# Routed experts: blocks copied out of one packed gather, in place of a gather product for each pair of groups

### What is the reference?

```python
def hier_moe(h, w_grp, b_grp, w_exp, b_exp, w_gate, w_up, w_down):
    ...
    pg = jax.nn.softmax((t @ w_grp).astype(jnp.float32) + b_grp, axis=-1)
    p_top, grp = lax.top_k(pg, 1)
    ...
    val, idx = lax.top_k(le_sel, MOE_TOP_K)
    wts = jax.nn.softmax(val, axis=-1) * p_top
    eid = grp * MOE_EXPERTS_PER_GROUP + idx
    combine = jnp.sum(jax.nn.one_hot(eid, MOE_EXPERTS, dtype=jnp.float32) * wts[..., None], axis=1)
    y = jnp.zeros_like(t)
    for gi in range(MOE_GROUPS):
        sl = slice(gi * MOE_EXPERTS_PER_GROUP, (gi + 1) * MOE_EXPERTS_PER_GROUP)
        a = jax.nn.silu(jnp.einsum('td,edh->teh', t, w_gate[sl])) * jnp.einsum('td,edh->teh', t, w_up[sl])
        a = a * combine[:, sl, None].astype(a.dtype)
        y = y + jnp.einsum('teh,ehd->td', a, w_down[sl]).astype(t.dtype)
    return y.reshape(B, S, D)
```

### What does the change do?

Each routed layer gathers all 512 pairs at once, packed in order of expert, in four halves of 8 products ahead of the first gate and up (two parts of 256 pairs by two halves of the 1024 features). ScalarE brings them into one packed tile. The blocks of a group are then copied by ScalarE from the packed tile to one of two block tiles, four copies for each group (eight smaller ones for group 0), each from a place that it loads into a register; for group 1 on, this is done behind the SiLU of the group before. The gathers inside the groups, their 0/1 matrices and their evacuations are gone; the routing chain on VectorE computes each pair's place in the packed order and each block's first place.

```diff
+PACKED = TOPK * T
...
+        packed = both[:, 0:4096].rearrange("p (k s) -> p k s", k=C)
+        packed_from = bass.AP(packed.tensor, packed.offset, [list(packed.ap[0]), [PACKED, C], [1, PACKED + BLK]])
+        xblk = [hT[:, 4 * b:4 * b + 4, :].rearrange("p c t -> p (c t)").rearrange("p (k s) -> p k s", k=C) for b in range(2)]
+        Dk = [Dp[:, :, :], kT[:, 1:3, :]]
...
+        E1_HALVES = 4
+        E1_DISPATCHES = 2
+        E1_MOVES = E1_LATER + 2
...
+                mmul(ps[:, 4, 99:131], rt_countB, K("before")[0:32, 0:32], start=True, stop=True)
...
+                mmul(ps[0:1, 4, 256:256 + E1_PLACES], K("ones")[0:32, 0:1], rt_cmp, start=True, stop=True)
+                mmul(ps[0:1, 4, 400:400 + E1_PLACES], rt_shift, rt_done, start=True, stop=True)\
...
-                def gather_first(half, bank):
+                def gather_half(p, half, bank):
                     for k in range(4 * half, 4 * half + 4):
                         for tt in range(TT):
-                            last = mmul(ps[:, bank, P * (k % 4):P * (k % 4) + P], h_tokk[:, tt, k, :],
-                                        D0[:, tt, :], start=(tt == 0), stop=(tt == 1))
+                            last = mmul(ps[:, bank + k % 4 // 2, T * (k % 2):T * (k % 2) + T], h_tokk[:, tt, k, :],
+                                        Dk[p][:, tt, :], start=(tt == 0), stop=(tt == 1))
                     last.then_inc(S("e1_xg_mm"), 1)
 
-                def gather_half(p, half, bank):
-                    if half == 0:
-                        pe.wait_ge(S("e1_D"), E1_DISPATCHES * m + p + 2)
-                    n = pair_slots(p)
-                    for k in range(4 * half, 4 * half + 4):
-                        for tt in range(TT):
-                            last = mmul(ps[:, bank + k % 4 // 2, T * (k % 2):T * (k % 2) + n], h_tokk[:, tt, k, :],
-                                        Dp[:, tt, 0:n], start=(tt == 0), stop=(tt == 1))
-                    last.then_inc(S("e1_xg_mm"), 1)
-
                 def gate_up(g):
-                    xs = xpair[(g - 1) // 2 % 2 if g else 1]
-                    s0 = P * ((g - 1) % 2) if g else 0
-                    pe.wait_ge(S("e1_xg_ready"), x0 + (min(g + 3, E1_HALVES) if g else 1))
+                    pe.wait_ge(S("e1_xs"), E1_MOVES * m + (g + 2 if g else 1))
                     for a in range(2):
...
                             if g == 0 and a == 0 and k == 4:
-                                pe.wait_ge(S("e1_xg_ready"), x0 + 2)
+                                pe.wait_ge(S("e1_xs"), E1_MOVES * m + 2)
                             for j in range(4):
-                                last = mmul(ps[32 * j:32 * j + 32, a, 0:ff], xs[:, k, s0 + 32 * j:s0 + 32 * j + 32],
+                                last = mmul(ps[32 * j:32 * j + 32, a, 0:ff], xblk[g % 2][:, k, 32 * j:32 * j + 32],
                                             w[j][:, ff * k:ff * k + ff], start=(k == 0), stop=(k == C - 1))
                                 if k == C - 1:
                                     last.then_inc(S("slot_used"), 1)
...
-                gather_first(1, 6)
+                gather_half(0, 0, 0)
+                pe.wait_ge(S("e1_D"), E1_DISPATCHES * m + 2)
+                gather_half(1, 0, 2)
+                gather_half(0, 1, 6)
+                pe.wait_ge(S("e1_xg_ready"), x0 + 2)
+                gather_half(1, 1, 2)
...
                         last.then_inc(S("lr_mm"), 1)
-                        gather_half(0, 0, 4)
                     if g:
                         scatter(g - 1)
                     hidden_T(g)
-                    if (at := e1_gather_at(g)) is not None:
-                        gather_half(*at, 0)
                     down(g)
                 scatter(E1_GROUPS - 1)
...
-                def gathered_first(half, bank):
-                    act.wait_ge(S("e1_xg_mm"), x0 + half + 1)
-                    for c in range(4):
-                        by, add = gathered_gain(m, 4 * half + c)
-                        last = func(xpair[1][:, 4 * half + c, 0:P], ps[:, bank, P * c:P * c + P],
-                                    ACT.Identity, scale=by, bias=add)
-                    last.then_inc(S("e1_xg_ready"), 1)
-
                 def gathered(p, half, bank):
-                    act.wait_ge(S("e1_xg_mm"), x0 + 2 * p + half + 3)
-                    n = pair_slots(p)
+                    act.wait_ge(S("e1_xg_mm"), x0 + 2 * half + p + 1)
                     for c in range(4):
                         k = 4 * half + c
                         by, add = gathered_gain(m, k)
-                        last = func(xpair[p % 2][:, k, 0:n], ps[:, bank + c // 2, T * (c % 2):T * (c % 2) + n],
+                        last = func(packed[:, k, T * p:T * p + T], ps[:, bank + c // 2, T * (c % 2):T * (c % 2) + T],
                                     ACT.Identity, scale=by, bias=add)
                     last.then_inc(S("e1_xg_ready"), 1)
 
-                gathered_first(0, 0)
-                gathered_first(1, 6)
+                def blocks(g):
+
+                    for j in range(4):
+                        q = E1_LATER * j + g - 1
+                        at = act.value_load(ids[0:1, 2, q:q + 1], min_val=0, max_val=PACKED)
+                        last = func(xblk[g % 2][:, :, 32 * j:32 * j + 32], packed_from[:, :, bass.ds(at, BLK)], ACT.Copy)
+                    last.then_inc(S("e1_xs"), 1)
+
+                for half in range(2):
+                    if half:
+                        act.wait_ge(S("e1_xs"), E1_MOVES * m + 1)
+                    gathered(0, half, (0, 6)[half])
+                    gathered(1, half, 2)
+                    act.wait_ge(S("e1_xg_ready"), x0 + 2 * half + 2)
+                    act.wait_ge(S("fixed_ready"), m + 1)
+                    for j in range(4):
+                        at = act.value_load(fixed_at[0:1, j:j + 1], min_val=0, max_val=PACKED)
+                        last = func(xblk[0][:, 4 * half:4 * half + 4, 32 * j:32 * j + 32],
+                                    packed_from[:, 4 * half:4 * half + 4, bass.ds(at, BLK)], ACT.Copy)
+                    last.then_inc(S("e1_xs"), 1)
                 for g in range(E1_GROUPS):
                     act.wait_ge(S("slot_used"), n0 + 12 * g + 4)
                     func(sg[:, 0:ff], ps[:, 0, 0:ff], ACT.Silu).then_inc(S("e1_sg"), 1)
                     if g == 0:
                         act.wait_ge(S("lr_mm"), m + 1)
                         func(sqb[:, :], psf(2, 2), ACT.Copy).then_inc(S("lr_ready"), 1)
-                        gathered(0, 0, 4)
-                    if (at := e1_gather_at(g)) is not None:
-                        gathered(*at, 0)
+                        act.wait_ge(S("ids_ready"), m + 1)
+                    if g + 1 < E1_GROUPS:
+                        blocks(g + 1)
                     act.wait_ge(S("slot_used"), n0 + 12 * g + 12)
                     for h in range(2):
                         func(Yg[:, 512 * h:512 * h + 512], ps[:, 6 + h, :], ACT.Copy).then_inc(S(f"e1_Y{h}"), 1)
...
                                      K("bump").rearrange("p (o n) -> p o n", o=1).to_broadcast([P, TT, E1]), ALU.add))
                 link(V.tensor_tensor(rt_at, rt_rank, K("first").rearrange("p (o n) -> p o n", o=1)
...
-                link(V.tensor_copy(rt_base, ps[:, 4, 64:99]))
+                link(V.tensor_copy(rt_base, ps[:, 4, 64:131]))
+                link(V.tensor_tensor(rt_end, rt_base[0:32, 34:35], rt_nblk, ALU.add))
+                V.tensor_scalar(rt_done, iota[0:32, 0:E1_PLACES], rt_end, None, ALU.is_ge)
                 V.tensor_scalar(rt_cmp, iota[0:32, 0:E1_PLACES], rt_base[0:32, 34:35], None, ALU.is_ge)\
                     .then_inc(S("blocks_ready"), 1)
+                link(V.tensor_tensor(rt_pr, rt_le,
+                                     rt_base[:, 35:67].rearrange("p (o n) -> p o n", o=1).to_broadcast([P, TT, E1]), ALU.add))
+                for a in range(2):
+                    last = V.tensor_tensor(rt_ohat[:, a, :, :], rt_oh[:, a, :, :], rt_pr, ALU.mult)
+                link(last)
+                link(V.tensor_reduce(rt_pos.rearrange("p (b a) -> p b a", b=2), rt_ohat, AX, ALU.add))
+                link(V.tensor_tensor(Lp[:, :, :, :].rearrange("p b a n -> p (b a) n"),
+                                     rt_pos.rearrange("p (b o) -> p b o", o=1).to_broadcast([P, 2 * TT, 4]),
+                                     K("chunk").rearrange("p (o n) -> p o n", o=1).to_broadcast([P, 2 * TT, 4]),
+                                     ALU.subtract))
+                V.tensor_copy(fixed_at[0:1, :], rt_base[0:1, 35:67:8]).then_inc(S("fixed_ready"), 1)
+                dispatch1(0)
...
-                link(V.tensor_tensor(Lp[:, :, :, :].rearrange("p b a n -> p (b a) n"),
...
+                link(V.scalar_tensor_tensor(rt_count, iota[0:1, 0:E1_PLACES], float(BLK), ps[0:1, 4, 400:400 + E1_PLACES],
+                                            ALU.mult, ALU.add))
```

(91 more changed lines are left out.)

### What does the profiler show before the change?

How to read it: one execution, slowest core, us unless ns; L and a number is a source line. 1 busy time by engine, 2 the same in 40 slices (tenths; PEclk the granted TensorE clock), 3 DMA queues, 4 the chain that set the end, 5 groups by cost and what they waited for, 6 DMA issues and landing times.

```text
span 2132.1 us, 31488 instructions
## 1 busy us (share of the span) xinstructions
PE 1752.3 (82%) x13449; PEld 1097.5 (51%) x13449; DVE 442.5 (21%) x1076; ACT 400.3 (19%) x937; POOL 0.6 (0%) x5
## 2 busy tenths in 40 slices
PE   7989998999999989899996575656899986665556
PEld 5868665667576655587852131211577541322213
DVE  3343211123633111125210010000143200100002
ACT  3041211123523111234111000000232310000001
POOL 0000000000000000000000000000000000000000
PEclk9999999999999999999998787786899988878878
DMA  9878899987538999953599999999927699999997
GB/s 358 275 271 318 339 406 391 365 245 244 204 147 322 366 399 383 309 177 121 221 408 420 421 421 422 421 422 421 369 85 268 265 412 421 420 422 422 421 422 296
DMA packets 186898, 716.28 MB, mean 336 GB/s; under 512 B 28636, under 2 KB 96136, under 8 KB 117768
## 3 DMA queue, kind: packets, MB, share of 16 engines
q1 hardware_dynamic: 186044, 713.75, 85.4%
q10 hardware_dynamic: 716, 0.53, 0.1%
HBM read 826.43 MB, written 1.05 MB: 388 GB/s over the span
## 4 chain that ended last, share of the span: by engine, by line
PE 54%; DMA 35%; DVE 4%; SPq 3%; ACT 2%; issue 1%; DVEq 0%
DMA ring<-in_w 28%; PE ps L1043 20%; PE ps L1512 6%; PE ps L1421 6%; DMA ring<-in_moe_w_up 5%; PE ps L1449 3%; PE ps L1431 3%; PE ps L1563 2%; PE ps L1405 2%; PE ps L1020 2%; PE ps L1188 1%; SPq L849 1%; DMA ring<-in_ada_w 1%; PE ps L1109 1%; SPq L915 1%
## 5 line engine op out<-in xcount | busy, mean ns | idle before, releaser
L1512 PE MATMUL ps<-ring,ptb 128*32 128x512 f32 x1904 | 302.7, 790 | 193.5 <-DMA ring<-in_w 181.2
L1512 PEld LDWEIGHTS ps<-ring,ptb 128*32 128x32 f32 x1904 | 79.9, 139 | 402.0 <-issue 387.7
L1563 PE MATMUL ps<-ring,pb 128*32 128x512 f32 x1024 | 150.4, 735 | 70.4 <-DMA ring<-in_w 69.0
L1043 PE MATMUL ps<-xT,ring 128*128 128x256 f32 (+2 forms) x640 | 137.4, 383 | 0.8 <-ACT xT L1863 0.5
L1563 PEld LDWEIGHTS ps<-ring,pb 128*32 128x32 f32 x1024 | 39.9, 131 | 173.1 <-issue 167.6
L1043 PEld LDWEIGHTS ps<-xT,ring 128*128 128x128 f32 (+2 forms) x640 | 113.9, 185 | 25.1 <-issue 8.4
L1043 PE MATMUL ps<-hT,ring 128*128 128x256 f32 x544 | 121.7, 387 | 1.5 <-ACT hT L1865 1.5
L2678 DVE TENSOR_TENSOR kT<-pb,ps 128x1024 f32<-128x1024 f32 x8 | 9.8, 1221 | 509.9 <-ACT pb L2068 509.9
L1043 PEld LDWEIGHTS ps<-hT,ring 128*128 128x128 f32 x544 | 105.5, 195 | 16.9 <-issue 1.9
L1421 PE MATMUL ps<-ring,vt 128*32 128x256 f32 x1536 | 92.2, 398 | 17.6 <-DMA ring<-in_moe_w_up 14.9
L1421 PE MATMUL ps<-ring,yT 128*32 128x256 f32 x1536 | 91.5, 397 | 10.8 <-DMA ring<-in_moe_w_up 10.8
(11 more groups left out here) (497 smaller groups left out, 1959.1 us busy)
## 6 DMA issues: line engine op xcount, KB each, us to landing
ring<-in_w SPq DMA_DIRECT2D x358, 1024.0 KB
ring<-in_moe_w_gate SPq DMA_DIRECT2D x96, 1024.0 KB
ring<-in_moe_w_up SPq DMA_DIRECT2D x96, 1024.0 KB
ring<-in_moe_w_down SPq DMA_DIRECT2D x96, 1024.0 KB
ring<-in_ada_w SPq DMA_DIRECT2D x48, 1024.0 KB
ring<-in_diff_w_in SPq DMA_DIRECT2D x12, 1024.0 KB
ring<-in_w_o SPq DMA_DIRECT2D x8, 1024.0 KB
ring<-in_ple_gate_w SPq DMA_DIRECT2D x8, 1024.0 KB
```

Source lines behind the costliest of these rows:

```text
L1043: last = mmul(o, l, r, start=start, stop=stop)
L1512: last = mmul(ps[32 * j:32 * j + 32, 2 * a + h, :], xg[:, k, 32 * j:32 * j + 32], w[j][2 * k2 + h], start=(k == 0), stop=(k == C - 1))
L1563: last = mmul(ps[32 * j:32 * j + 32, 6 + h, :], hidT2[:, c, 32 * j:32 * j + 32], w[j][2 * c2 + h], start=(c == 0), stop=(c == C - 1))
```

### How fast was the old version?

| | before |
|---|---|
| median of 3 runs | 2137.41 us (2127.37 to 2139.05) |
| span of the profiled execution | 2132.1 us |
| busy share of the span | PE 82%, DVE 21%, ACT 19% |
| chain that ended last | PE 54%, DMA 35% |
| PE, group gathers, both layers (L1405) | 80.2 us busy, 384 records |
| PE, gather of group 0, both layers (L1395) | 7.5 us busy, 64 records |
| layer 0, DMA share, slices of 10 us from 210 to 450 us | 0.61 0.51 1.01 0.97 1.01 1.02 1.01 0.93 1.01 1.02 1.01 0.77 0.99 1.01 1.01 1.01 1.02 1.01 1.01 0.96 0.90 0.42 0.59 0.95 |
| layer 1, DMA share, slices of 10 us from 650 to 890 us | 0.16 0.98 0.96 0.96 0.99 0.99 0.78 0.99 0.95 1.02 1.01 0.88 1.01 1.01 0.95 0.68 1.01 1.01 1.02 1.02 0.97 0.37 1.00 |

### What did the forecast say?

Weight loads were taken to set the pace for most of the routed layers. Later release less returns gave +3.5 and +3.7 us, together about +7, plus perhaps 2 for VectorE: 2146 us, 8 times in 10 between 2123 and 2165.

### What happened to the run time?

Run time stayed within half a per cent, up by 0.46%.

| | before | after |
|---|---|---|
| median of 11 runs | 2131.62 us (2127.37 to 2139.05) | 2142.27 us (2138.85 to 2147.24) |
| after to before | | 1.0046, 95% interval 1.0033 to 1.0059 |
| span of the profiled execution | 2132.1 us | 2145.5 us |
| layer 0, from the statistics ahead of the routing to the first sum into the residual | 252.9 us | 260.4 us |
| layer 1, the same | 254.5 us | 257.5 us |

The changed kernel is slower by 10 us, about half a per cent. The two routed layers together are 10.4 us longer in the traces, so the loss lies there. The profiled execution of the changed kernel is the slowest of its 11, and the rest of its longer span (3 us) lies behind the routed layers, where the change only moves tiles and constants.

A forecast was written before the change was run, and what follows sets the result against it.

The forecast's parts named there:

- late start: Ahead of group 0 in each routed layer: longer gather, last evacuation and copies release the first slots about 13 us later.
- 2 us for VectorE: Routing on VectorE: its longer work was said to add perhaps 2 us to the time.
- two of its classes: Outcome classes for the whole kernel: within 0.5%, chance 0.37; slower by over 0.5%, chance 0.43.
- What comes back from the loads: Slices under the DMA ceiling, where loads waited for TensorE: 4 us back in layer 0, 8 us in layer 1.
- What comes back in the tail behind the last awaited load: Layer ends: gathers removed, less a copy of some 0.5 us left open; 5.5 us back in layer 0, 1.3 in layer 1.
- The way to the other side: Groups paced more by TensorE: half of 38 us per layer comes back, 2125 us; no own chance, faster by over 0.5% 0.2.

### Why was the prediction right in time and mechanism, and which terms were off?

The main cause of the slower time is the later start of the weight loads: with the packed gather ahead of the first products, the first ring slot is released 15.4 us later in layer 0 and 16.1 us later in layer 1, counted in each layer from the statistics of the normalisation ahead of its routing. The same delay put into the kernel before (products without use ahead of group 0) cost 34.5 us: TensorE waited for loads as long as without it (26.4 against 27.0 us), so nothing of it was made good. The rest of the change, above all the gathers taken out of the groups, gives back about two thirds of that, and 10 us are left.

- **The time.** Forecast were 2146 us from a base of 2137 us, 9 us more; measured were 2142.3 against 2131.6 us, 10.7 us more. The direction and the mechanism, a late release against what the loads give back, held in the runs: with group 0's own gather back ahead of its products, and the packed gather behind its gate and up, the release returned to within 0.8 us of before, and the time was level with before (0.9974 to 1.0009). That the sum came so close is in part luck. For both layers it put 28 us of late start (13 us each, and 2 us for VectorE) against 18.8 us that come back; measured were 31.5 against 21.1 us, both larger. By layers it said 3.5 and 3.7 us longer, and 7.4 and 3.0 us were measured. And 0.5% slower is the border between two of its classes: slower by more had the chance 0.43, and 0.46% was measured (0.33 to 0.59%).
- **The late start was under-sized: 13 us said, 15.4 and 16.1 us measured.** The forecast took 10.3 us for the longer gather and 2.6 us for the last evacuation and copies behind it. In layer 1 the gathers began 0.7 us later against the statistics, with more work on VectorE ahead of them, and took 10.3 us more, as forecast. What was under-sized is the part behind them. ScalarE, not the last gather, set the pace: a copy with its register load took 0.63 us, so that the first four copies held up the evacuations, and TensorE stood 3.3 us. And the rest of that gate and up ran slowly, which the forecast put at nothing: 96 records took 7.15 us behind that wait, where 128 took 7.04 us before. At the old rate the 96 would take 5.3 us, so 1.9 us are lost, in a slice whose granted clock is 0.84. With group 0's copies left out, the release came 4.3 and 5.1 us earlier and the kernel took 6.7 us less.
- **What comes back from the loads: 4 and 8 us said, 5.5 and 10.9 us measured.** In layer 0 the wait for the last load that TensorE awaited reads, in the chain before and in the chain after,

```profile
375.69 15.93 DMA ring<-in_moe_w_up
...
385.30 15.85 DMA ring<-in_moe_w_up
```

  It landed 198.7 us after the statistics (at 202.44 us), where it was 188.9 us (at 202.75 us): 9.8 us later behind a start that was 15.4 us later. In layer 1 it landed 5.2 us later behind one that was 16.1 us later. These are net sums, with every slower product ahead of that load in them. The idle time in the loads was read rightly as a place for gain, but here only work taken out between a release and the next drew on it. A later expectation, that the same idle time would also swallow part of a late start, was wrong: the delay alone, with the gathers in their groups, lengthened the layers by 19.7 and 17.9 us, more than its 16 us.
- **What comes back in the tail behind the last awaited load: 5.5 and 1.3 us said, 2.4 and 2.3 us measured.** In layer 0 the changed kernel waited longer for that load, and its products then ran slower. The timeline shows three halves of a gate and up (64 records) of the changed kernel, the last of them cut off at the end of the view, and then the half of the kernel before at the place of that last one:

```profile
379.07 5.35 PE L1413 MATMUL ps<-ring,hT 128*32 128x256 f32 x64 [3.77 <-DMA ring<-in_moe_w_up]
...
393.95 3.66 PE L1413 MATMUL ps<-ring,hT 128*32 128x256 f32 x64 [1.51 <-DMA ring<-in_moe_w_gate]
...
401.39 3.21 PE L1413 MATMUL ps<-ring,hT 128*32 128x256 f32 x28 [3.78 <-DMA ring<-in_moe_w_up]
...
391.86 3.66 PE L1421 MATMUL ps<-ring,yT 128*32 128x256 f32 x64 [2.70 <-DMA ring<-in_moe_w_up]
```

  Behind 3.8 us of waiting 64 records took 5.35 us, behind 1.5 us the same 64 took 3.66 us; 28 records in 3.21 us are twice the time for each, at the tail's start, and the whole half took 6.49 us. Before, the half at that place stood behind a wait of 2.70 us and took 3.66 us. These 2.8 us are most of the 3.1 us by which layer 0's tail gave back less than was said.
- **Where 56 us of TensorE time went.** By their durations 76.4 us of gathers in the groups and 7.1 us ahead of them were replaced by 27.7 us, so that 56 us were saved. Yet the layers grew by 10.4 us. Waits for loads grew by 29.3 us; the gate and up products took 197.6 us where they took 183.7 us, 13.9 us more for the same 3072 records; the copy of the transposed hidden, 0.5 us each, stands open for 11.4 us more; and the two stalls of group 0 are 6.4 us. That is 61 us, 5 us more than was saved; of the rest of the 10.4 us some 2 us are smaller waits and some 3 us other products, those added to the routing among them. The page's rows on gate and up, of before:

```profile
L1421 PE MATMUL ps<-ring,vt 128*32 128x256 f32 x1536 | 92.2, 398 | 17.6 <-DMA ring<-in_moe_w_up 14.9
L1421 PE MATMUL ps<-ring,yT 128*32 128x256 f32 x1536 | 91.5, 397 | 10.8 <-DMA ring<-in_moe_w_up 10.8
```

  and of the changed kernel:

```profile
L1413 PE MATMUL ps<-ring,hT 128*32 128x256 f32 x3072 | 197.6, 416 | 65.1 <-DMA ring<-in_moe_w_up 37.4
```

- **The way to the other side**, that TensorE paces the groups and half of the 38 us per layer comes back, was put at 2125 us. With 54 us cut out of the groups of the kernel before and the start left alone, the gain was 14.4 us: about a quarter. From the kernel with the delay alone to the changed one, whose release is as late, it was more, 24.2 us (2166.5 to 2142.3 us), a third of the 76 us, with the cost of the copies in it; still short of the half, and behind starts that cost 34.5 us.

The runs leave open why gate and up ran slower with the pure delay (188.4 against 183.7 us), which makes up most of what it cost beyond its length. They also leave open why the kernel with the early release only drew level: there the packed gather holds group 0's down slots, freed 44.8 us after the statistics where it was 37.1 us, and the copy of the transposed hidden stands open for 11.4 us. A packed gather that holds neither gate and up nor down slots wasn't tried.

### What carries over to other kernels?

Before moving work out of a loop to its front, ask what the front holds shut: here it held the whole ring of weight slots, and 16 us of later release in each layer cost more than 56 us fewer products could return. Loads and products released each other by turns here, and a delay at the start was paid in full, although the loads had idle time later; what drew on that idle time was taking products out between a release and the next, and of 54 us taken out 14.4 us showed. So size the two sides apart, the first release by the timeline and the loop by its waits.

### What did the runs show of the hardware?

- A product that has waited for its load can pay twice. In the changed kernel the granted clock was 0.63 from 380 to 384.5 us, a mean over the two levels of 1.2 and 2.4 GHz, behind 3.77 us without a product, and 64 records took 5.35 us instead of 3.66 us:

```profile
380.00:384.50 4.50, 4.50 (x53) 2.77 (x46) 0.00 (x0) 0.00 (x0) 0.00 (x0) 0.63 1.00 411
```

  The Trainium skill, page "TensorE: Matmul & The Clock Gate", section "HAM oscillation — how this bites in real kernels", describes a loop whose waits for loads let the clock fall so that each tile starts slow. The trace agrees in part. Of the 22 halves behind a wait for a load in the two layers of the changed kernel, nine ran slowly: all eight behind 3.77 us or more, and one behind 2.18 us. But in the kernel before one half took the full-rate 3.66 us behind a wait of 3.69 us, so the last wait alone doesn't tell. Of the 13.9 us that gate and up took longer in all, 6.5 us lie in halves behind a wait for a load and 3.8 us in group 0 around its wait for the copies; the rest lies in others.
- On ScalarE a copy from a place held in a register, 128 partitions by 128 elements, took 0.31 us with 0.32 us ahead of it in which ScalarE stood idle, and the next started no sooner than 0.63 us later. One of 256 elements took 0.42 us with 0.21 us ahead of it, 0.63 us as well, here with group 0's copies left out:

```profile
677.45 0.42 ACT L2018 ACTIVATE hT<-both 128x256 f32 x1 [0.21 <-issue]
```

  So in these runs the elements didn't set the rate. That the register load ahead of each copy did is the likely reading; no run leaves it out.
